# Interleaving the weighing of attention values with the projection matmuls, in place of weighing at the end of a slot

### Which function is being tuned?

```python
def latent_layer(x, c, ...):
    h = rmsnorm(x, g_pre_l) * (1.0 + scale) + shift
    aq, ak, av, ag, bq, bk, bv, bg, cq, ... = split_branches(h, w_in_l)      # h @ w_in
    o_a = window_attn(rope_2d(aq), rope_2d(ak), av, ca_k, ca_v, sink_l)
    o_b = neighborhood_attn(bq, bk, bv, cb_k, cb_v, rpb_l)
    ...
    return finish(x, (o_a, o_b, o_c, o_d), (ag, bg, cg, dg), w_out_l, g_post_l, gate)

# both attentions, per block of queries:
    s = concat(q @ k_near.T * scale + mask_or_bias, q @ k_ctx.T * scale)
    p = softmax(s)
    o = p_near @ v_near + p_ctx @ v_ctx
```

### What does the change do?

In each slot the second and third turn and the first two weigh groups are reordered: `weigh(f)` comes behind `turn(f + 1)` and ahead of the next fill, where all weigh groups came behind the last fill. The number of projection matmuls in a slot with a unit of the projection stays 14 (2, 3, 3, 3, 3 becomes 2, 3, 4, 2, 3); in the slots with whole pieces it stays 1, 2, 2, 1, 2.

```diff
                 for slot in range(2 * NT + 1):
-                    woven = (2, 3, 3, 3, 3) if slot // 2 + LEAD < len(UNIT_ORDER[a.name]) else (1, 2, 2, 1, 2)
+                    woven = (2, 3, 4, 2, 3) if slot // 2 + LEAD < len(UNIT_ORDER[a.name]) else (1, 2, 2, 1, 2)
                     if slot < 2 * NT:
                         scores(slot)
                         fill(woven[0])
@@
                     n = len(fills_of(plan.near((slot - 1) // 2) + CT)) if slot else 0
                     more = slot < 2 * NT
-                    for f in range(n):
-                        turn(slot - 1, f)
-                        fill(woven[2 + f] * more)
-                    for f in range(n, 3):
-                        fill(woven[2 + f] * more)
-                    for f in range(n):
-                        weigh(slot - 1, f)
+                    if n > 0:
+                        turn(slot - 1, 0)
+                    fill(woven[2] * more)
+                    if n > 1:
+                        turn(slot - 1, 1)
+                    if n > 0:
+                        weigh(slot - 1, 0)
+                    fill(woven[3] * more)
+                    if n > 2:
+                        turn(slot - 1, 2)
+                    if n > 1:
+                        weigh(slot - 1, 1)
+                    fill(woven[4] * more)
+                    if n > 2:
+                        weigh(slot - 1, 2)
                 leave(pe)
```

### What does the profiler show before the change?

The page is one execution under the profiler, slowest core; times in us unless marked ns, Lnnn a source line. Parts: engine busy times, 40 slices in busy tenths (PEclk is TensorE's granted clock), DMA queues, the critical chain, the costliest instruction groups (busy, mean ns, idle before and its releaser), DMA issues.

```text
span 3733.9 us, 71094 instructions
## 1 busy us (share of the span) xinstructions
PE 3531.6 (95%) x27041; PEld 2535.0 (68%) x27041; DVE 2773.3 (74%) x5602; ACT 1265.6 (34%) x3545; POOL 668.4 (18%) x858
## 2 busy tenths in 40 slices
PE   6888999999999999899989989999999999979998
PEld 5766778778874456555568878787888545655554
DVE  4556567845987977899965665875589788889996
ACT  3411333333432122344444123333344211224443
POOL 2112020212001156100011120202110104520000
PEclk9999999999999999899999999999999999979999
DMA  6433221133233434423423132113322333343322
GB/s 237 137 104 114 71 77 55 65 110 107 69 119 95 126 105 137 139 103 112 155 86 108 46 99 73 64 57 115 104 71 80 122 103 123 114 154 120 106 103 88
DMA packets 247266, 389.39 MB, mean 104 GB/s; under 512 B 30577, under 2 KB 175185, under 8 KB 246801
## 3 DMA queue, kind: packets, MB, share of 16 engines
q1 hardware_dynamic: 179600, 233.19, 20.1%
q0 software_dynamic: 39968, 122.30, 8.7%
q10 hardware_dynamic: 27360, 29.36, 2.5%
HBM read 264.42 MB, written 122.25 MB: 104 GB/s over the span
## 4 chain that ended last, share of the span: by engine, by line
PE 77%; DVE 10%; issue 2%; SPq 2%; DMA 1%; ACT 1%; POOL 0%; DVEq 0%; ACTq 0%; POOLq 0%
PE ps L1288 27%; PE ps L1685 14%; PE ps L1336 12%; PE ps L1475 4%; PE ps L1457 4%; PE ps L1444 3%; PE ps L1638 2%; PE ps L1600 2%; PE ps L1448 2%; DVE e_t L2367 1%; PE ps L1510 1%; PE ps L1663 1%; PE ps L1579 1%; PE ps L1404 1%; DVE e_t L2381 1%
## 5 line engine op out<-in xcount | busy, mean ns | idle before, releaser
L1288 PE MATMUL ps<-w_sb,s_t 128*128 128x256 f32 x3456 | 846.0, 387 | 48.5 <-DVE s_t L2343 24.7
L1288 PEld LDWEIGHTS ps<-w_sb,s_t 128*128 128x128 f32 x3456 | 632.8, 193 | 153.2 <-DVE s_t L2343 38.9
L1288 PE MATMUL ps<-w_sb,hT 128*128 128x256 f32 x2592 | 643.0, 387 | 36.0 <-ACT row_t L1856 22.9
L1288 PEld LDWEIGHTS ps<-w_sb,hT 128*128 128x128 f32 x2592 | 476.8, 193 | 109.7 <-issue 23.2
L1685 PE MATMUL ps<-wo_sb,mT 128*128 128x512 f32 x1152 | 536.5, 605 | 2.6 <-ACT mT L2079 2.6
L1336 PE MATMUL ps<-w_sb,hT 128*128 128x512 f32 x1152 | 534.8, 605 | 0.5 <-issue 0.5
L2321 DVE TENSOR_TENSOR row_t<-ps,p_t 128x256 f32<-128x256 f32 x324 | 136.5, 422 | 385.2 <-PE ps L1288 364.0
L1072 POOL DMA_DIRECT2D projected<-row_t x216 | 117.8, 546 | 1315.7 <-DVE row_t L2371 709.4
L1336 PEld LDWEIGHTS ps<-w_sb,hT 128*128 128x128 f32 x1152 | 207.3, 191 | 208.2 <-issue 202.4
L1685 PEld LDWEIGHTS ps<-wo_sb,mT 128*128 128x128 f32 x1152 | 206.6, 191 | 207.5 <-issue 197.3
L1856 ACT ACTIVATE p_t<-ps 128x256 f32<-128x256 f32 x324 | 124.3, 384 | 545.6 <-PE ps L1288 519.4
(11 more groups left out here) (265 smaller groups left out, 5952.1 us busy)
## 6 DMA issues: line engine op xcount, KB each, us to landing
projected<-row_t POOLq DMA_DIRECT2D x288, 256.0 KB, 2.4
w_sb<-in_w_in ACTq DMA_DIRECT2D x40, 512.0 KB, 4.8
hg_raw<-projected SPq DMA_DIRECT2D x72, 256.0 KB, 4.3
out_streams<-y_t POOLq DMA_DIRECT2D x36, 512.0 KB, 4.8
wa<-in_w_ada SPq DMA_DIRECT2D x10, 1536.0 KB, 6.8
hg_braw<-projected SPq DMA_DIRECT2D x108, 128.0 KB, 2.8
hg_raw<-projected SPq DMA_DIRECT2D x36, 384.0 KB, 3.3
mx_t<-mixed SPq DMA_DIRECT2D x36, 384.0 KB, 5.8
```

What stands on the lines that cost most here:

```text
L1288: mm = nc.tensor.matmul(ps[:, (u.run + k) % 2, 0:HB], x[:, c], w_blk[:, at[w], c * HB:(c + 1) * HB], start=opens and c == 0, stop=(c == KH ...
```

### How fast was the old version?

| | |
|---|---|
| time before, median of 3 runs | 3735.9 us (3730.75 to 3736.73) |
| the profiled execution's own time | 3735.9 us |
| its span in the profile | 3733.9 us |
| TensorE matmul (PE) busy | 3531.6 us, 95% |
| TensorE weight load (PEld) busy | 2535.0 us, 68% |
| VectorE (DVE) busy | 2773.3 us, 74% |
| ScalarE (ACT) busy | 1265.6 us, 34% |
| mean granted TensorE clock | 0.974 of full speed |

### Did it help?

The kernel now needs 1.7% more time.

The changed kernel takes 3798.61 us (median of 4 runs, 3790.54 to 3801.58), the kernel before beside it 3733.32 us (3725.71 to 3736.73). The ratio is 1.0174, 95% interval 1.0156 to 1.0192: 65 us slower. The forecast was 3788 us with a range of 3757 to 3812 us.

A forecast was written before the change was run, and what follows sets the result against it. The prediction took TensorE to bound the attention stages. Some 520 added changes of tile shape at 0.10 us each, 52 us, on 3735.9 us gave 3788 us, range 3757 to 3812 us, with no gain from less waiting.

The forecast's parts named there:

- That TensorE is the limit there: In the attention stages TensorE hardly waits; its largest wait over the whole span, for VectorE's s_t, sums to 24.7 us.
- The count of borders: Latent slots go from three tile-shape changes to seven; with window and context slots, some 520 are added.
- The price of a border: Each added change of tile shape on TensorE costs 0.10 us, 52 us in all.
- one and a half times its price: Upper case for the added tile-shape changes on TensorE: 78 us in all; at half, 26 us.
- The gain: If shape changes hide and earlier weighing frees pT, part of TensorE's 24.7 us wait goes: about 3725 us; faster 0.06.
- The room for the copies: In the attention stages, ScalarE's and VectorE's copies of pT keep enough room on either order; no cost was added.

### Why the prediction held, and which term was mis-sized

**The main cause.** The change is 65 us slower (ratio 1.0174) because it adds changes of tile shape on TensorE, the engine that sets the pace of the attention stages. The weigh matmuls, which multiply the exponentials by the values, use 128*64 tiles; the turns, which transpose the exponentials, and the projection use 128*128. At the borders looked at, places where the shape changes, the weights of the next matmul were not loaded ahead: the load started within 0.01 us of its matmul, where from projection to turn, one shape, it started 0.21 us ahead. TensorE's busy time in the four attention stages rose by 82.0 us with the same matmuls at the same granted clock of 1.00. With the weighs recast as 128*128 matmuls, the same change of order lowered that busy time by 4.2 us and made the kernel 17.3 us faster (3839.63 to 3822.33 us). That pair of runs shows that the cost hangs on the change of shape. How it divides between the late load and other work at a border was not measured.

**That TensorE is the limit there** held. It was idle for 27.5 of 1508.4 us in these stages, and the added busy time came through to the end: the stages grew by 65.6 us, and the rest of the program took 2.4 us less.

**The count of borders** held. The prediction counted four more in a slot with three turns, some 520 in all. With one of the two weigh groups put back at the end of the slot, which leaves 272 added borders, the kernel took 3773.19 us and TensorE's busy time in these stages rose by 44.0 us, against 82.0 with both moved: 0.16 us a border in either case.

**The price of a border was mis-sized.** The prediction put 0.10 us on each, read from the group ahead of a border, which took that much too long, and took the same for borders that its rows did not show. That left out most of what follows a border. In one slot of the changed kernel a moved weigh group costs 0.36 us for its two borders: 0.10 ahead of it, 0.15 within it and at its end, 0.11 in the projection records behind it. Over all borders it is 82.0 / 520 = 0.16 us. At that price the sum would have been 82 us, not 52, and beyond the 78 us that the prediction got at one and a half times its price. (Its stated range, 3757 to 3812 us, is not quite that of its sum, 3762 to 3814.) At 0.36 us each the 260 trips into the other shape and back would cost 94 us; the loads of the turns waited 11.2 us less for copies than before (13.2 to 2.0), which may be the difference, but that is not shown. Part of it could be read in the kernel before, at the border from scores to projection:

```profile
1019.69 1.13 PE L1288 MATMUL ps<-w_sb,hT 128*128 128x256 f32 x4
1020.66 0.38 PE L1404 MATMUL ps<-ident,nei_q_raw 128*128 128x128 f32 x2
```

Four projection records take 0.97 us there, not the 0.86 that four of them take elsewhere.

**The gain was left out of the sum.** The prediction named less waiting for VectorE's s_t only as the way to a faster kernel, and its sum put the gain at nothing. It came: TensorE's idle time in the attention stages fell by 16.4 us, of which 8.5 is this wait (15.0 to 6.5 us) and 4.6 its wait, in the last slot of a stage, for VectorE's copies of turned blocks (5.0 to 0.4 us). So the term too small (30 us) and the gain left out (16 us) partly cancelled; that the forecast of 52 us came so near to the measured 65 is in part luck.

**The room for the copies** held. The prediction said that the copies of the turned blocks out of their one PSUM bank keep enough room in either order. That is so for the change as a whole, and only because its parts go together. With the new spread of the projection matmuls alone, and the weighs left at the end, the kernel took 3754.17 us, 25 us more than before: two projection matmuls, 0.86 us, were too little between the second and the third turn, and the loads of the turns waited 47.1 us for VectorE's copies in place of 13.2. In the change the first weigh group stands there too, and they waited 2.0 us. That run had been expected to show no cost, from a count of borders alone.

### What carries over to other kernels?

On a saturated TensorE, count the changes of tile shape in an inner loop before interleaving short matmuls, and keep matmuls of one shape together; here each trip into another shape and back cost 0.36 us in the slot read, and all of them 82.0 us, where the interleaving removed 16.4 us of idle time. Read the price from three stretches, the group ahead, the moved group and the group behind it, as the gap ahead of a border shows only a part. The cost showed as busy time, not as idle time, so a higher busy time for the same instructions at the same clock is a sign to look for. It is not proof by itself: with the new spread of the projection alone busy time rose by 14.7 us without any border, in a run whose loads waited for copies. The start of the load beside that of its matmul tells the two apart. And compare stretches that hold the same records: cut at the first weigh matmul, a stage of the changed kernel has 10 to 12 records more than before.

### What did the runs show of the hardware that was not expected?

The first matmuls behind a change of shape are slow too: four projection records behind a lone 128*64 weigh group took 0.97 us in place of 0.86, though elsewhere the same records follow one another at 0.215 us with their loads running beside them. With 128*128 weighs, half as many matmuls, the kernel was 110 us slower in the old order (3839.63 to 3729.32 us), so the 128*64 shape is still worth its borders: sixteen of its records inside a group took 0.47 us, 0.029 each, where six of the 128*128 records, each with the work of two, took 0.61 us (1022.20 to 1022.81), 0.10 each.
